# Weighing the last layer's modulation gate for the tokens only

## The chip, the cores and the metric

The kernel runs on one core of a Trainium2 chip. The metric is device time in microseconds for one execution, as the median of a few runs. The engines named below are TensorE (PE in the rows; PEld is its weight load), VectorE (DVE), ScalarE (ACT), GpSimd (POOL) and SyncE (SP), which issues most of the DMAs.

## The reference, cut to what matters

The reference runs one block and then a second block of two layers over the tokens (`x_lat`, 512 of them) and a context (`x_ctx`, 256 rows). Each of the two layers takes a shift, a scale and a gate from a modulation of a condition vector, once for the tokens (`c`) and once for the context (`c_ctx`):

```python
def modulation(cond, w, b):
    m = jax.nn.silu(cond) @ w + b
    return jnp.split(m, 3, axis=-1)
...
for i in range(DEPTH_2):                      # DEPTH_2 = 2
    update_ctx = i < DEPTH_2 - 1
    sh_l, sc_l, g_l = modulation(c, mod_w[i], mod_b[i])
    sh_c, sc_c, g_c = modulation(c_ctx, mod_w[i], mod_b[i])
    h_lat = rms_norm_2(x_lat, norm_g[i]) * (1.0 + sc_l[:, None, :]) + sh_l[:, None, :]
    h_ctx = rms_norm_2(x_ctx, norm_g[i]) * (1.0 + sc_c) + sh_c
    ...
    x_lat = x_lat + g_l[:, None, :] * y_lat
    if update_ctx:
        x_ctx = x_ctx + g_c * y_ctx
return rms_norm_2(x_lat, final_g)
```

In the last layer (`i` = 1) the context is not updated, so `g_c` of that layer enters no output. Its shift and scale for the context are used.

## The kernel before

**The modulation.** Each layer's 1024 x 3072 modulation weight is taken in 12 chunks of 256 columns (`MOD_COLS`), numbered m = 0 to 11. Chunks 0 to 3 are the shift, 4 to 7 the scale, 8 to 11 the gate; `MOD_LATE` is 8. A chunk is loaded by SP (`sp_mod`, L699) into one of two buffers `mod_raw`, as 128 partitions x 8 slices x 256 columns. `dve_weigh` (L1501 for the first slice, L1504 for the others) multiplies each slice by one value of the condition vector per partition and adds it to a running sum `mod_sum`, once for the tokens (n = 0) and once for the context (n = 1): 16 scalar_tensor_tensor instructions for a chunk. An instruction waits until the one that wrote the same running sum is done, which is the one before the last, as the two kinds alternate. `pe_product` (L1519) then sums over the partitions on PE: for each half of 128 columns and each kind it loads the sums as weights and streams a single column of ones, in float32; the trace shows two passes for each such matmul, so 8 for a chunk. `dve_mod_set` (L1526) adds the bias and writes two columns, tokens and context, into `modT`.

**Where the last layer's gate is made.** Chunks 0 to 7 of layer 1 are made far ahead. Chunks 8 to 11 are made during the output projection of layer 0 (job `wo2`, eight weight chunks, tiles u = 0 to 7 of 128 output features, each for 512 tokens and 256 context rows; `pe_even_out`, `dve_even_out`). On DVE, chunk 8 is weighed before tile 0's residual, and chunks 9, 10, 11 before those of tiles 2, 4 and 6 (`LATE_WEIGHED`), each behind `dve_mod_set` of the chunk before. On PE the products follow tiles 1, 3 and 5; the last stands inside tile 7, between its matmuls for the tokens and those for the context (`LATE_PRODUCT`, `late_product`). On DVE the last `dve_mod_set` stands ahead of tile 7's residual.

**What stands around it.** Every matmul of the projections is done as three (`mm3`, L787), with each operand split into a high and a low part. Weights come in 128 x 1024 chunks: SP loads into one of four places `raw`, ACT rounds the high part (`act_round`, L709), POOL subtracts it to get the low part `w_lo` (L768), PE waits for that, and SP reuses a place when `w_lo` of the chunk four earlier is done. For each `wo2` tile, DVE adds the gated product to the tokens (`dve_residual`, L2742) and to the context (L2747), ACT squares the tokens (L2728) and then rounds the weight chunk three further on, and DVE adds the squares (L1130). So the rounding of a later weight chunk waits, in ACT's order, behind DVE's residual of the tile. The rounding behind tile 7 is that of `u0`'s third chunk.

**After it.** `pe_odd_projections` sums the squares (L2824, L2828), waits for the `w_lo` of `u0`'s first three chunks, runs 10 matmuls whose result is not used (`pe_idle`, L793), spreads the norm's statistic (L1069), runs 6 more such matmuls, and starts job `u0` when DVE and ACT have applied the norm (L1113, L1093, L1106). `wo3`, the projection of layer 1, reads the gate for the tokens alone (`modT[:, layer, 16 + u, 0:1]`, with `ctx` False).

Of the kernel before, what the change touches and what calls it, by code (L numbers as in the profile page):

```python
# [17 lines left out]
DT = D_MODEL // P  # L18
# [134 lines left out]
MOD_LATE = 2 * D_MODEL // MOD_COLS  # L153
# [10 lines left out]
def build(nc, a):  # L164
    PE, ACTE, DVE, POOL, SP = nc.tensor, nc.scalar, nc.vector, nc.gpsimd, nc.sync
# [46 lines left out]
    def bank(b, n=512, off=0, parts=P):  # L212
        return ps[0:parts, b * 512 + off:b * 512 + off + n]

    def col(name, i=0):
        c = places[name] + i
        return cols[:, c:c + 1]
# [200 lines left out]
    act_chain, dve_chain = nc.alloc_semaphore("act_chain"), nc.alloc_semaphore("dve_chain")  # L418
    chained = dict(act=0, dve=0)
# [217 lines left out]
    def dve_step(ins):  # L637

        ins.then_inc(dve_chain, 1)
        chained["dve"] += 1  # L640
# [663 lines left out]
    def pe_first_projections():  # L1304
        pe_x()
        up_ = pe_gemm("up_", X, ready=lambda n, k: PE.wait_ge(*n_lo("h", k)))
        for _ in range(4):
            next(up_)
        pe_columns()
        next(up_)  # L1310
        next(up_)
        pe_lambda()
        run(up_)

        def with_mod(m0):
            def after(u):
                if u % 2 == 0 and m0 + u // 2 >= 0:
                    pe_product(0, m0 + u // 2)
            return after

        PE.wait_ge(*lam_summed("cols"))
        run(pe_gemm("q", X, after_tile=with_mod(-1)))
        run(pe_gemm("k", X, after_tile=with_mod(3)))
        run(pe_gemm_tokens("v", TOKENS["v"], after_pair=lambda p: pe_product(0, 7 + p)))
        pe_product(0, MOD_CHUNKS - 1)
# [13 lines left out]
    def dve_first_projections():  # L1339
        up_ = dve_copied("up_")  # L1340
        for _ in range(4):
            next(up_)
        dve_columns()
        run(up_)
        for b in range(CB):
            DVE.wait_ge(*rms("mem", b))
            DVE.reciprocal(statistics("mem")[1][:, b:b + 1], statistics("mem")[0][:, b:b + 1]).then_inc(*rstd.by("mem", b))
        dve_after()
        for m in range(MOD_CHUNKS):
            dve_weigh(0, m)  # L1350
            if m:
                dve_mod_set(0, m - 1)
        dve_mod_set(0, MOD_CHUNKS - 1)
# [132 lines left out]
    mod_flat = modT[:].rearrange("p l t c -> p (l t) c")  # L1486

    def mod_sum(layer, m):
        return mod_sums[layer][m % len(mod_sums[layer])]

    def dve_weigh(layer, m):
        DVE.wait_ge(mod_landed[m % 2], 16 * (layer * MOD_CHUNKS // 2 + m // 2 + 1))
        if m >= len(mod_sums[layer]):
            DVE.wait_ge(*product(layer, m - len(mod_sums[layer])))
        w = mod_raw[m % 2][:].rearrange("p (k n) -> p k n", k=DT)
        at = chained["dve"]
        for k in range(DT):
            for n in range(2):
                out, c = mod_sum(layer, m)[:, n, :], cond[:, k, n:n + 1]
                if k == 0:  # L1500
                    dve_step(DVE.scalar_tensor_tensor(out, w[:, k, :], c, zero1.to_broadcast([P, MOD_COLS]), ALU.mult, ALU.add))  # L1501
                else:
                    DVE.wait_ge(dve_chain, at + 2 * k + n - 1)
                    ins = DVE.scalar_tensor_tensor(out, w[:, k, :], c, out, ALU.mult, ALU.add)  # L1504
                    if (k, n) == (DT - 1, 1):
                        ins.then_inc(*weighed.by(layer, m))
                    else:
                        dve_step(ins)

    def mod_bank(layer, m):  # L1510
        return (7, 3)[m % 2] if layer == 1 and m >= MOD_LATE else 4 + m % 2

    def pe_product(layer, m):
        PE.wait_ge(*weighed(layer, m))
        if m >= 2:
            PE.wait_ge(*mod_set(layer, m - 2))
        for o in range(2):
            for n in range(2):
                ins = PE.matmul(bank(mod_bank(layer, m), 1, 2 * o + n), mod_sum(layer, m)[:, n, o * P:(o + 1) * P], ones[:, 0:1])  # L1519
        ins.then_inc(*product.by(layer, m))  # L1520

    def dve_mod_set(layer, m):
        DVE.wait_ge(*product(layer, m))
        for o in range(2):
            t = layer * 3 * DT + 2 * m + o
            ins = DVE.tensor_scalar(mod_flat[:, t, :], bank(mod_bank(layer, m), 2, 2 * o), col("mod_b_2", t), None, ALU.add)  # L1526
        ins.then_inc(*mod_set.by(layer, m))


# [565 lines left out]
    def dve_ffn():  # L2095
# [39 lines left out]
        for c in range(24):  # L2135
            u, kk = divmod(c, 3)
            if c % 2 == 0 and 4 <= c < 4 + 2 * MOD_LATE:
                dve_mod_set(1, c // 2 - 2)
            if c % 2 == 0 and c < 2 * MOD_LATE:
                dve_weigh(1, c // 2)  # L2140
            if c == 15:
                for b in range(CB):
                    DVE.wait_ge(*rms("c0", b))
                    DVE.reciprocal(statistics("c0")[1][:, b:b + 1],
                                   statistics("c0")[0][:, b:b + 1]).then_inc(*rstd.by("c0", b))
            if kk == 2:
                DVE.wait_ge(*freed_act("dn", u))
                if u < DT - 1:
                    dve_add_square("down", u)
# [650 lines left out]
    def dve_even_out():  # L2800
        run(dve_gated("ag", qT3["A"], ghi, glo, lambda u: u, silu_t, silu_t, ALL))
        run(dve_gated("bg", qT3["B"], ghi, glo, lambda u: 4 + u, silu_t, silu_t, ALL))
        dve_clear("layer")
        done = dve_residual("wo2", "layer", 0, True)
        for u in range(DT):
            for m, at in LATE_WEIGHED.items():
                if at == u:
                    if m:
                        dve_mod_set(1, MOD_LATE + m - 1)
                    dve_weigh(1, MOD_LATE + m)  # L2810
            if u == DT - 1:
                dve_mod_set(1, MOD_CHUNKS - 1)
            next(done)
# [466 lines left out]
```

## Time and profile before

| what | value |
|---|---|
| median of 3 runs | 1772.61 us (1768.92 to 1773.26) |
| profiled execution | span 1770.6 us from the first to the last instruction; what lies around the span is not shown apart |
| PE busy | 1716.5 us, 97% of the span, 9338 instructions |
| DVE busy | 998.6 us, 56%, 2024 instructions |
| ACT, POOL busy | 740.3 us, 42%; 621.2 us, 35% |
| mean granted clock of TensorE | 0.990 |

A group of rows states a start and a length in microseconds from the start of the span. In the chain that ended last, each piece is work, or a wait, that held up what came after it. A busy time is the sum of instruction lengths, which may overlap a little as the next begins while the last drains.

### The profile page before, as it was taken

Reading aid. Unit: us, or ns where it says so; the run is one execution under the profiler, and the core shown is the slowest. Engines: PE = TensorE matmul, PEld = TensorE weight load, DVE = VectorE, ACT = ScalarE, POOL = GpSimd, SP = SyncE. Lnnn points to the kernel's source line nnn. Section 1 sums busy time; section 2 is a strip of 40 time slices with the busy share of each in tenths; the row PEclk is TensorE's granted clock in tenths of the full one; section 3 lists DMA queues with packets and bytes.
Section 4 is the critical chain, followed back from the end, with each engine's and each line's share of the span. In section 5 each row is a group of like instructions: output and inputs, shape, how many; then the busy total and the mean of one; then the engine's idle time right before and its main releaser. Section 6 shows DMA issues by size and latency. Waiting matters only on the chain.

```text
span 1770.6 us, 24448 instructions
## 1 busy us (share of the span) xinstructions
PE 1716.5 (97%) x9338; PEld 1378.4 (78%) x9338; DVE 998.6 (56%) x2024; ACT 740.3 (42%) x1465; POOL 621.2 (35%) x272
## 2 busy tenths in 40 slices
PE   8999999899999999999999999999999999999997
PEld 6889777688888888888888876755568888896686
DVE  4799544542222455555695315666753667985563
ACT  5222354552333454444323441466753225225553
POOL 3776232252334454444464222100002233521142
PEclk9999999999999999999999999999999999999998
DMA  8566221132224223333563221100002442321031
GB/s 239 156 178 179 78 68 52 48 111 80 84 73 142 83 87 101 99 96 92 173 181 113 84 80 48 36 2 1 2 1 66 135 124 75 87 71 33 29 96 48
DMA packets 255154, 156.28 MB, mean 88 GB/s; under 512 B 6017, under 2 KB 250942, under 8 KB 255038
## 3 DMA queue, kind: packets, MB, share of 16 engines
q1 hardware_dynamic: 251518, 147.12, 28.5%
q10 hardware_dynamic: 3520, 7.60, 1.3%
q8 instruction: 75, 1.23, 0.3%
q14 instruction: 41, 0.34, 0.1%
HBM read 152.60 MB, written 2.10 MB: 87 GB/s over the span
## 4 chain that ended last, share of the span: by engine, by line
PE 89%; DVE 4%; ACT 3%; issue 2%; POOL 1%; DMA 1%; SPq 0%; ACTq 0%; DVEq 0%
PE ps L787 68%; PE ps L2423 4%; PE ps L2434 3%; PE ps L2455 3%; PE ps L1555 1%; PE ps L1519 1%; PE ps L1571 1%; POOL w_lo L768 1%; DMA mod_raw<-in_mod_w 1%; ACT w_hi L709 1%; PE ps L1563 1%; PE ps L2459 1%; PE ps L2171 1%; DVE pg L3132 0%; PE ps L1203 0%
## 5 line engine op out<-in xcount | busy, mean ns | idle before, releaser
L768 POOL TENSOR_TENSOR w_lo<-w_raw,w_hi 128x1024 fp32r<-128x1024 f32 (+1 forms) x220 | 565.2, 2574 | 1073.4 <-ACT w_hi L709 1073.0
L787 PE MATMUL ps<-h_hi,w_lo 128*128 128x512 f32 x1088 | 433.7, 399 | 10.5 <-DVE h_lo L1106 2.9
L787 PE MATMUL ps<-h_hi,w_hi 128*128 128x512 f32 x1088 | 424.7, 390 | 0.0
L787 PE MATMUL ps<-h_lo,w_hi 128*128 128x512 f32 x1088 | 424.4, 390 | 0.0
L787 PEld LDWEIGHTS ps<-h_hi,w_lo 128*128 128x128 f32 x1088 | 204.8, 188 | 59.9 <-issue 6.5
L709 ACT ACTIVATE w_hi<-w_raw 128x1024 fp32r<-128x1024 f32 (+1 forms) x220 | 228.7, 1045 | 39.8 <-PE ps L787 22.8
L787 PEld LDWEIGHTS ps<-h_hi,w_hi 128*128 128x128 f32 x1088 | 204.6, 188 | 43.9
L787 PEld LDWEIGHTS ps<-h_lo,w_hi 128*128 128x128 f32 x1088 | 204.8, 188 | 41.5 <-issue 1.4
L1504 DVE SCALAR_TENSOR_TENSOR mod_sums_odd<-mod_raw,small,mod_sums_odd 128x256 f32<-128x256 f32 x168 | 108.0, 714 | 0.0
L2511 ACT ACTIVATE probs<-probs,small 128x512 f32<-128x512 f32 (+3 forms) x128 | 93.3, 729 | 10.3 <-DVE small L2528 8.8
L2434 PE MATMUL ps<-ident,probs 128*128 128x128 f32 x528 | 84.0, 283 | 7.4 <-DVE probsT L2540 5.2
L2434 PEld LDWEIGHTS ps<-ident,probs 128*128 128x128 f32 x528 | 56.8, 141 | 40.7 <-issue 26.6
L2011 ACT ACTIVATE conv<-ps,cols 128x512 f32<-128x512 f32 x44 | 34.3, 779 | 127.3 <-DVE ps L2102 127.3
L1504 DVE SCALAR_TENSOR_TENSOR mod_sums<-mod_raw,small,mod_sums 128x256 f32<-128x256 f32 x168 | 83.9, 571 | 0.0
L2966 DVE SCALAR_TENSOR_TENSOR ps<-u_T,cols,ps 128x512 f32<-128x512 f32 x116 | 76.8, 744 | 0.0
L2490 ACT ACTIVATE probsT<-ps 128x256 f32<-128x256 f32 (+2 forms) x128 | 49.0, 383 | 65.5 <-PE ps L2434 63.4
L2102 DVE TENSOR_TENSOR ps<-ps,up_scale 128x512 f32<-128x512 f32 x44 | 30.7, 698 | 79.8 <-PE ps L787 76.0
L2540 DVE COPY probsT<-ps 128x256 f32<-128x256 f32 (+2 forms) x128 | 56.1, 439 | 34.6 <-PE ps L2434 33.8
L787 PE MATMUL ps<-f_hi,w_lo 128*128 128x512 f32 x176 | 71.1, 404 | 0.0
L787 PE MATMUL ps<-f_hi,w_hi 128*128 128x512 f32 x176 | 69.8, 396 | 0.0
L787 PE MATMUL ps<-f_lo,w_hi 128*128 128x512 f32 x176 | 69.2, 393 | 0.0
L787 PE MATMUL ps<-c_hi,w_lo 128*128 128x256 f32 x192 | 54.8, 285 | 0.0
(425 smaller groups left out, 3294.8 us busy)
## 6 DMA issues: line engine op xcount, KB each, us to landing
w_raw<-in_w_in SPq DMA_DIRECT2D x56, 512.0 KB, 5.3
mod_raw<-in_mod_w SPq DMA_DIRECT2D x24, 1024.0 KB, 5.4
w_raw<-in_w_up SPq DMA_DIRECT2D x44, 512.0 KB, 3.8
w_raw<-in_od_w_in SPq DMA_DIRECT2D x28, 512.0 KB, 3.8
w_raw<-in_ev_w_in SPq DMA_DIRECT2D x20, 512.0 KB, 3.7
w_raw<-in_w_down SPq DMA_DIRECT2D x16, 512.0 KB, 4.0
w_raw<-in_w_mem_kv SPq DMA_DIRECT2D x8, 512.0 KB, 3.9
w_raw<-in_w_attn_branch SPq DMA_DIRECT2D x8, 512.0 KB, 3.7
```

The source lines that it names most:

```text
L709: ACTE.activation(whi[:, p, 0:n], raw[:, p, 0:n], ACT.Copy).then_inc(*chunk_hi.by(c))
L768: POOL.tensor_tensor(wlo[:, p, 0:n], raw[:, p, 0:n], f(whi[:, p, 0:n]), ALU.subtract).then_inc(*chunk_lo.by(c))
L787: ins = PE.matmul(out, l, r, start=first and n == 0, stop=last and n == 2)
L1504: ins = DVE.scalar_tensor_tensor(out, w[:, k, :], c, out, ALU.mult, ALU.add)
L2011: ACTE.activation(w, bank(ring_bank("up", n)), ACT.Identity, scale=col("conv_w", t + 4 * FT), bias=col("conv_b", t)).then_inc(*ffn_id.by(n))
L2423: ins = PE.matmul(ps[:, pair_bank(s) * 512 + off:pair_bank(s) * 512 + off + w], u["q"][s], u["k"][s][:, at:at + w])
L2434: ins = PE.transpose(bank(b, P, k * P), probs[s][p % 2][:, at:at + P], ident[:])
L2455: PE.matmul(ps[s * HEAD:(s + 1) * HEAD, b * 512 + lo:b * 512 + hi], u0["v"](k, s), probsT[s][g % 2][:, k, lo:hi], start=n == 0, stop=n == ...
L2490: ACTE.activation(turned_to(probsT, p, s, part), bank(5, len(part) * P).rearrange("p (k n) -> p k n", n=P), ACT.Copy).then_inc(*p_copied_a ...
L2511: ins = ACTE.activation(S, S, ACT.Exp, bias=neg_max[:, s:s + 1], scale=-1.0, accum_out=total[:, s:s + 1])
L2540: DVE.tensor_copy(turned_to(probsT, p, s, part), bank(4, len(part) * P).rearrange("p (k n) -> p k n", n=P)).then_inc(*p_copied_dve.by(x_, ...
L2966: dve_step(DVE.scalar_tensor_tensor(so_far, src, wcol, so_far_, ALU.mult, ALU.add))
```

## The change

For chunks 8 to 11 of layer 1, `dve_weigh` computes the tokens' sum alone: 8 instructions instead of 16, each now waiting for the one directly before it. `pe_product` makes two matmuls instead of four, and `dve_mod_set` writes one column instead of two. Column 1 of the gate of layer 1 in `modT` is then never written. Chunks 0 to 7 of layer 1, all of layer 0, the DMAs, and the order of all else are as before.

```diff
+    def mod_kinds(layer, m):
+        return 1 if layer == 1 and m >= MOD_LATE else 2
+
     def dve_weigh(layer, m):
...
-        at = chained["dve"]
+        at, kinds = chained["dve"], mod_kinds(layer, m)
         for k in range(DT):
-            for n in range(2):
+            for n in range(kinds):
                 out, c = mod_sum(layer, m)[:, n, :], cond[:, k, n:n + 1]
...
-                    DVE.wait_ge(dve_chain, at + 2 * k + n - 1)
+                    DVE.wait_ge(dve_chain, at + kinds * (k - 1) + n + 1)
                     ins = DVE.scalar_tensor_tensor(out, w[:, k, :], c, out, ALU.mult, ALU.add)
-                    if (k, n) == (DT - 1, 1):
+                    if (k, n) == (DT - 1, kinds - 1):
                         ins.then_inc(*weighed.by(layer, m))
...
         for o in range(2):
-            for n in range(2):
+            for n in range(mod_kinds(layer, m)):
                 ins = PE.matmul(bank(mod_bank(layer, m), 1, 2 * o + n), mod_sum(layer, m)[:, n, o * P:(o + 1) * P], ones[:, 0:1])
...
-            ins = DVE.tensor_scalar(mod_flat[:, t, :], bank(mod_bank(layer, m), 2, 2 * o), col("mod_b_2", t), None, ALU.add)
+            kinds = mod_kinds(layer, m)
+            ins = DVE.tensor_scalar(mod_flat[:, t, 0:kinds], bank(mod_bank(layer, m), kinds, 2 * o), col("mod_b_2", t),
+                                    None, ALU.add)
```

## Rows read from the trace of the kernel before

**Rows 1.** The page's chain that ended last: shares of the span by engine.

```profile
PE 89%; DVE 4%; ACT 3%; issue 2%; POOL 1%; DMA 1%; SPq 0%; ACTq 0%; DVEq 0%
```

**Rows 2.** The chain in order of time, 1380 to 1560 us: start, length, engine, output, line, instructions.

```profile
1396.35 0.79 PE ps L1519 x8
...
1431.24 0.79 PE ps L1519 x8
...
1445.84 0.80 PE ps L1519 x8
...
1446.66 0.35 DVE mod_T L1526 x2
1447.01 0.67 DVE x_T L2742
...
1449.36 2.36 POOL w_lo L768
...
1451.96 3.71 PE ps L793 x10
...
1460.15 22.18 PE ps L787 x96
```

**Rows 3.** PE's timeline at the product of chunk 10: start, length, instruction.

```profile
1431.08 0.95 PE L1519 MATMUL ps<-ones,mod_sums 128*128 128x1 f32 x8
1431.88 0.47 PE L787 MATMUL ps<-g_hi,w_lo 128*128 128x512 f32 x1
1432.20 0.39 PE L787 MATMUL ps<-g_lo,w_hi 128*128 128x512 f32 x1
```

**Rows 4.** PE's timeline at 1482 us, another sum over partitions, of four passes.

```profile
1482.18 0.50 PE L1037 MATMUL ps<-ones,diag_c 128*128 128x1 f32 x4
1482.54 0.48 PE L787 MATMUL ps<-h_hi,w_lo 128*128 128x512 f32 x1
1482.86 0.39 PE L787 MATMUL ps<-h_lo,w_hi 128*128 128x512 f32 x1
```

**Rows 5.** PE's weight loads at the product of chunk 8.

```profile
1396.07 0.98 PEld L1519 LDWEIGHTS ps<-ones,mod_sums 128*128 128x128 f32 x8
```

**Rows 6.** DVE's timeline: chunk 11's weighing and the residual behind it.

```profile
1433.98 3.03 DVE L1501 SCALAR_TENSOR_TENSOR mod_sums_odd<-mod_raw,small 128x256 f32<-128x256 f32 x2
1436.93 5.62 DVE L1504 SCALAR_TENSOR_TENSOR mod_sums_odd<-mod_raw,small,mod_sums_odd 128x256 f32<-128x256 f32 x14
1442.48 0.74 DVE L2742 SCALAR_TENSOR_TENSOR x_T<-ps,mod_T,x_T 128x512 f32<-128x512 f32 x1
```

**Rows 7.** POOL's timeline beside chunk 11's weighing.

```profile
1434.11 2.62 POOL L768 TENSOR_TENSOR w_lo<-w_raw,w_hi 128x1024 fp32r<-128x1024 f32 x1 [3.97 <-ACT w_hi L709]
```

**Rows 8.** DVE's timeline: an instruction that waits for the one directly before it (L2714 for L2704).

```profile
1380.27 1.02 DVE L2704 SCALAR_TENSOR_TENSOR silu<-silu,ps 128x512 f32<-128x512 f32 x2 [4.46 <-ACT silu L2691]
1381.33 0.96 DVE L2714 SCALAR_TENSOR_TENSOR silu<-silu,q_B 128x768 f32<-128x768 f32 x1
```

**Rows 9.** All of L1504: shortest, median and longest in ns, first and last start.

```profile
L1504 DVE SCALAR_TENSOR_TENSOR mod_sums_odd<-mod_raw,small,mod_sums_odd x168: 471/473/2653, 46.1 to 1442.1; 128x256 f32<-128x256 f32 x168
```

**Rows 10.** Stretches: length, then busy us of PE, PEld, DVE, ACT, POOL, then PEclk, DMA share, GB/s.

```profile
1413.00:1431.00 18.00, 18.00 (x110) 16.00 (x110) 12.32 (x24) 3.17 (x4) 5.01 (x2) 1.00 0.40 117
1452.00:1453.00 1.00, 1.00 (x5) 0.84 (x6) 0.00 (x0) 0.99 (x2) 0.00 (x0) 0.99 1.10 382
1453.00:1454.00 1.00, 1.00 (x4) 0.81 (x3) 0.00 (x0) 0.91 (x1) 0.02 (x1) 0.50 1.02 394
1456.00:1457.00 1.00, 1.00 (x8) 1.00 (x8) 0.00 (x0) 0.00 (x0) 0.34 (x1) 0.80 0.01 3
```

**Rows 11.** Who waited for `w_lo`, whole span: us, times, longest.

```profile
PEld ps L787 <- POOL w_lo L768: 3.7, 3, 1.8
PE ps L793 <- POOL w_lo L768: 0.7, 1, 0.7
```

## The prediction

> **What bounds the kernel now.** I read the page's chain first, to see which engine's time is the kernel's time: PE carries 89% of it and DVE 4% [rows 1]. The change removes work from both, so the question is which of the removed pieces lie in that chain. The chain in order of time answers it: through the whole output projection `wo2` it is PE alone, and PE's four late products are pieces of it, 0.79 to 0.80 us each [rows 2]. The windows agree: between 1413 and 1431 us PE is busy 18.00 of 18.00 us, DVE 12.32 [rows 10]. None of DVE's weighing is in the chain. The chain leaves PE just once here: the last product ends, DVE sets the gate (0.35 us) and adds tile 7's residual, ACT squares it and rounds `u0`'s third weight chunk, POOL makes its low part (2.36 us from 1449.36), and only then do the unused matmuls of L793 start at 1451.96, after a PE wait of 0.7 us [rows 2, 11]. From there it runs on to `u0`'s first matmul at 1460.15 [rows 2].
>
> **PE's part: the term that counts.** In PE's timeline the product of chunk 10 takes from 1431.08 to the next projection matmul at 1431.88, so 0.80 us for 8 passes [rows 3]. Afterwards it has 4. The nearest row for that is another sum over partitions with the same shape, at 1482.18: 4 passes, next matmul at 1482.54, so 0.36 us [rows 4]. Both are followed by the same gap of 0.32 us to the second projection matmul [rows 3, 4], so nothing is hidden behind the group. The saving is 0.80 - 0.36 = 0.44 us for a product, 1.76 us for four. The other bound is plain halving: 4 x 0.40 = 1.6 us. I take 1.8, as the row of four passes is the same operation; the two ends differ by 0.2 us.
>
> One rule speaks against this saving. The eight weight loads of a product stretch over 0.98 us in the trace, one after another at about 0.11 us, as long as the product itself [rows 5]: they are not hidden. The Trainium skill (TensorE: Matmul & The Clock Gate, section "Architectural detail: the array is 16× 32×32, not 1× 128×128") says that TensorE's queue can pull weight loads ahead of matmuls still in flight; if that hid these loads behind the long projection matmuls, the product would give back little, which is a rival below. The measured 0.80 and 0.36 us decide for me.
>
> **Does all of it reach the end?** The first three products lie in an unbroken stretch of PE work, so each moves all that follows. The fourth stands between tile 7's token matmuls and its context matmuls, and two paths go on from it. PE's own path gets the 0.44 us directly. DVE's path gets it too, since `dve_mod_set` waits for that product and stands ahead of tile 7's residual in DVE's order; residual, square, rounding and `w_lo` follow. Both paths to L793 thus move by the same 1.8 us, and the wait of 0.7 us between them stays. After that everything up to the end waits for data that come out of this chain, and I see no clock of its own (a load started long before) that would hold it.
>
> **DVE's part: nothing, because PE covers it.** It loses 4 x 8 = 32 instructions. The 14 instructions of L1504 take 5.62 us, one 0.473: starts are (5.62 - 0.47) / 13 = 0.40 apart, so they overlap [rows 6, 9]. Afterwards each waits for the one right before it. The trace shows such a pair: L2704's two end at 1380.27 + 1.02 = 1381.29, L2714 starts at 1381.33 [rows 8], 0.04 us later. A step then costs 0.47 + 0.04 = 0.51 us instead of 0.40. Chunk 11 is weighed from 1433.98 to 1442.55 now, with POOL's `w_lo` at 1434.11 to 1436.73 keeping the second instruction back [rows 6, 7]. I expect the first at 1433.98, the second free at about 1436.6, and six more: end near 1436.6 + 7 x 0.51 = 1440.2, some 2.4 us sooner. Busy time falls by 32 x 0.47 = 15 us, 998.6 to about 983. Already now the weighing ends 3.3 us before its product starts on PE (1442.55 against 1445.84 [rows 2]), and the chain shows no wait of PE ahead of the other three products either, so nothing on the path waits for it. If that cover were gone, the 2.4 us would be PE's.
>
> What DVE's relief does move: tile 6's residual, now at 1442.48 right behind the weighing [rows 6], hence ACT's rounding and POOL's `w_lo` of `u0`'s second chunk, and SP's next loads, all sooner. Tiles 0, 2 and 4 likewise. PE does not wait for these, only for the third chunk's `w_lo`, which hangs on the last product. `dve_mod_set` on one column instead of two is taken as equal: its two instructions take 0.35 us [rows 2] and can save only a part of that once, on the last; bounds 0 to 0.1 us. No DMA is added or removed, and no queue gets a new wait; the only new waits are DVE's own on the instruction before, and behind them stand tile 0, 2, 4 and 6's residuals.
>
> **Sum.** 1770.6 - 1.8 = 1768.8 us of span. The median of the runs stands 2.0 us above the span of the profiled execution, so 1772.6 - 1.8 = 1770.8 us. That is 0.1%. The three runs of before differ by 4.3 us (0.25%), so anything within 0.3%, 5.3 us, counts as no change here.
>
> **Rivals.**
> (a) *The product's loads are hidden, or the gain is given back ahead of L793.* For it: PE waits there for POOL anyway. Against it: the loads are exposed [rows 5], and POOL's work itself hangs on the product. It would give 1772.6.
> (b) *DVE's relief reaches the path.* Sooner weights would take away the 0.7 us wait at L793 and at most all of the 3.7 us in which PE's loads wait for `w_lo` anywhere [rows 11]: 1770.8 - 0.7 - 3.7 = 1766.4 at the utmost. Against it: the wait at L793 is for the chunk that DVE's weighing does not touch, and most of the 3.7 us must lie elsewhere in 1770 us.
> (c) *TensorE's clock.* The granted clock is 0.99 at 1452, 0.50 from 1453, 0.80 in the stretch at 1456 [rows 10], so about 3.4 us at the 1.2 GHz level, right after the wait before L793. Without that stretch its work would take half, 1.7 us less: 1769.1. A second one like it, in `u0`, would cost 1.7: 1772.5. I hold the loss for likelier, as the change takes PE work away just ahead of that wait and leaves the wait as it is. The Trainium skill (same page, section "Part 1: The HAM clock gate (the "warmup" mystery)") has half rate as the default and activity as what lifts it; by that rule the change can only add to the low stretch.
> (d) *Slower: the chained weighing becomes the late one.* If each of the seven waiting steps took as long as the longest L1504 in the trace, 2.65 us [rows 9], a weighing would take 0.47 + 7 x 2.65 = 19.0 us. Chunk 11, started at 1433.98 [rows 6], would end at 1453.0 for a product that starts at 1445.84 [rows 2]: PE would wait 7.2 us there, and as much at each of the other three at the most, 29 us. With half of that as the estimate it gives 1770.8 + 14 = 1785, with all of it 1800. It decides from (1445.84 - 1433.98 - 0.47) / 7 = 1.6 us a step. Against it: the pair in [rows 8] costs 0.04 us beyond its length, and the long ones are those that met POOL's `w_lo`, of which one falls beside a weighing.
>
> **Chances.** Likeliest case 0.67, its own range 1770 to 1771.5 before the scatter of runs. (a) 0.08; (b) 0.07; (c) 0.15, two thirds of it loss; (d) 0.03. Of the likeliest, (a) and (c), nearly all lies within 0.3%; (b) and a chance low median give faster 0.06, (d) and a chance high one slower 0.05, and 0.89 for the same. The range takes the scatter in: the fastest run before less 1.8 is 1767.1, the slowest with the gain lost 1773.3, and the clock adds a part of 1.7 on either side: 1766.8 to 1774.0.
>
> **What would show it.** Right: L1519 with 16 fewer passes, the four products at about 0.36 us each, PE's last projection matmul of `wo2` and the `w_lo` before L793 both 1.8 us sooner, the PE wait there still about 0.7 us, `u0` starting at about 1458.4, DVE busy near 983 us. Wrong: a PE wait ahead of any of the four late products (then (d)), `u0`'s start moved by clearly more or less than 1.8 us (then (a) or (c), by the granted clock between 1449 and 1470), or a changed length from `u0` to the end (then (b), or something I have not seen).

## The result, and the profile after

| what | before | after |
|---|---|---|
| median of 21 runs each | 1768.91 us (1766.17 to 1776.92) | 1766.64 us (1764.23 to 1770.86) |
| mean of the same runs | 1769.43 us | 1766.74 us |
| ratio after / before | | 0.9985, interval 0.9979 to 0.9991 |
| profiled execution: span | 1770.6 us | 1765.6 us (its time: 1767.29) |
| mean granted clock in it | 0.990 | 0.995 |
| DVE busy; instructions | 998.6 us; 2024 | 974.1 us; 1992 |
| PE instructions | 9338 | 9322 |

The change made the kernel faster by 2.3 us by the medians (0.13%) and by 2.7 us by the means (0.15%; the ratios here lie near those of the means): within what the prediction called no change, and on the side it forecast. The path that it named was right. Its number was not: 1766.64 us lies below the range (1766.8 to 1774.0), mainly since the level to which the 1.8 us were applied was 3.7 us too high (1772.61 from three runs, 1768.91 from twenty-one).

The chain of the changed kernel in order of time, same columns and stretch as in [rows 2]:

```profile
1396.49 0.34 PE ps L1523 x4
...
1430.72 0.34 PE ps L1523 x4
1431.06 13.82 PE ps L787 x72
1444.88 0.35 PE ps L1523 x4
...
1445.25 0.34 DVE mod_T L1531 x2
1445.60 0.67 DVE x_T L2748
...
1447.95 2.36 POOL w_lo L768
...
1450.54 3.62 PE ps L793 x10
...
1458.75 22.21 PE ps L787 x96
```

Each product is a piece of 0.34 to 0.35 us where it was 0.79 to 0.80 [rows 2], and the same links follow in the same order. PE's timeline at the product of chunk 10 answers to [rows 3]:

```profile
1430.56 0.50 PE L1523 MATMUL ps<-ones,mod_sums 128*128 128x1 f32 x4
1430.92 0.48 PE L787 MATMUL ps<-g_hi,w_lo 128*128 128x512 f32 x1
1431.24 0.39 PE L787 MATMUL ps<-g_lo,w_hi 128*128 128x512 f32 x1
```

From 1430.56 to 1430.92 are the 0.36 us read ahead from [rows 4], and the next gap is 0.32 us again. DVE's and POOL's timelines at chunk 11 answer to [rows 6, 7]:

```profile
1433.46 0.48 DVE L1505 SCALAR_TENSOR_TENSOR mod_sums_odd<-mod_raw,small 128x256 f32<-128x256 f32 x1
1433.97 5.63 DVE L1508 SCALAR_TENSOR_TENSOR mod_sums_odd<-mod_raw,small,mod_sums_odd 128x256 f32<-128x256 f32 x7
1439.53 0.75 DVE L2748 SCALAR_TENSOR_TENSOR x_T<-ps,mod_T,x_T 128x512 f32<-128x512 f32 x1
```

```profile
1433.59 2.61 POOL L768 TENSOR_TENSOR w_lo<-w_raw,w_hi 128x1024 fp32r<-128x1024 f32 x1 [5.93 <-ACT w_hi L709]
```

The weighing takes 1433.46 to 1439.60, 6.1 us instead of 8.6, still with one meeting with POOL's `w_lo` in it.

**Where the span's 5.0 us come from.** Not from the change, for the most part. Of the two profiled executions I take the start of the last gated product on DVE as a common mark (1381.33 before [rows 8], 1381.49 after). From there to `u0`'s first matmul it is 78.82 us before (to 1460.15 [rows 2]) and 77.26 us after: 1.56 us. From `u0`'s first matmul to the end it is 310.45 us before and 306.85 after, 3.6 us less, though the change touches nothing there. In the changed kernel's second execution (below) it is 310.65. What differs there is the clock. Stretches of both kernels, columns as in [rows 10]; before:

```profile
335.00:340.00 5.00, 4.08 (x19) 2.81 (x20) 3.95 (x15) 2.45 (x9) 0.00 (x0) 0.68 0.00 0
1090.00:1095.00 5.00, 5.00 (x15) 3.55 (x14) 2.47 (x4) 0.00 (x0) 0.00 (x0) 0.66 0.00 0
1630.00:1635.00 5.00, 5.00 (x26) 4.33 (x26) 0.00 (x0) 0.01 (x1) 0.00 (x0) 0.55 0.01 3
```

after:

```profile
335.00:340.00 5.00, 3.48 (x23) 2.37 (x23) 3.36 (x12) 3.25 (x13) 0.00 (x0) 1.00 0.00 0
1090.00:1095.00 5.00, 4.87 (x16) 2.88 (x17) 2.99 (x5) 0.00 (x0) 0.00 (x0) 1.00 0.33 97
1630.00:1635.00 5.00, 5.00 (x41) 3.58 (x42) 2.06 (x7) 1.55 (x5) 0.00 (x0) 1.00 0.23 69
```

Two of these stretches lie long before anything that the change touches, and still one execution ran them partly at the 1.2 GHz level and the other at 2.4 GHz. A low stretch does not always cost time: by the starts of the same PE instructions in both traces, the one at 335 us moved the kernel before against the changed one by less than 0.1 us, the one at 1090 by 1.6 us, and by the common mark the two stand within 0.16 us of each other, as the changed kernel had a longer low stretch of its own at 1005 us. What a stretch costs on the path is seen in one group of matmuls of the odd layer, which the change leaves alone, in the chain of before and of after:

```profile
1628.52 4.72 PE ps L3034 x32
```

```profile
1627.46 3.47 PE ps L3040 x32
```

The same 32 matmuls take 4.72 us with the low clock in them and 3.47 us without. By the last long projection's start (1715.56 before, 1711.34 after) the distance is 4.2 us, of which 1.3 were there at 1561 us; the last 0.8 us come in the low clock at the end.

### The profile page after: what moved, and what is told of

Its sections match the earlier page's. It is cut to its first block, busy times and chain, and to the rows that moved or that the text cites. A ratio compares the mean times of both kernels' runs of the same rounds, so it can differ in the third digit from the quotient of the medians.

```text
span 1765.6 us, 24384 instructions
## 1 busy us (share of the span) xinstructions
PE 1708.4 (97%) x9322; PEld 1372.6 (78%) x9322; DVE 974.1 (55%) x1992; ACT 740.4 (42%) x1465; POOL 640.5 (36%) x272
## 4 chain that ended last, share of the span: by engine, by line
PE 85%; DVE 6%; issue 3%; ACT 2%; SPq 1%; POOL 1%; DMA 1%; ACTq 0%; DVEq 0%
PE ps L787 65%; PE ps L2429 4%; PE ps L2440 3%; PE ps L2461 3%; POOL w_lo L768 1%; PE ps L1561 1%; DVE mod_sums L1508 1%; PE ps L1577 1%; DVE mod_sums_odd L1508 1%; PE ps L1523 1%; SPq L1169 1%; ACT w_hi L709 1%; PE ps L1569 1%; PE ps L2465 1%; PE ps L2177 1%
## 5 line engine op out<-in xcount | busy, mean ns | idle before, releaser
L768 POOL TENSOR_TENSOR w_lo<-w_raw,w_hi 128x1024 fp32r<-128x1024 f32 (+1 forms) x220 | 584.8, 2663 | 1052.0 <-ACT w_hi L709 1051.8
L1508 DVE SCALAR_TENSOR_TENSOR mod_sums_odd<-mod_raw,small,mod_sums_odd 128x256 f32<-128x256 f32 x154 | 94.7, 683 | 0.5
L787 PE MATMUL ps<-w_lo,h_hi 128*128 128x256 f32 x192 | 54.8, 285 | 0.2
```

Source lines behind the costliest of these rows:

```text
L768: POOL.tensor_tensor(wlo[:, p, 0:n], raw[:, p, 0:n], f(whi[:, p, 0:n]), ALU.subtract).then_inc(*chunk_lo.by(c))
L787: ins = PE.matmul(out, l, r, start=first and n == 0, stop=last and n == 2)
```

## The experiments

Each ratio is to the kernel before on the same chip. Beside it stands the distance in the profiled execution from the mark on DVE to `u0`'s first matmul, which leaves out what the clock does elsewhere, and whether the granted clock was low between that mark and the end of `u0`'s first 96 matmuls.

| kernel | ratio, interval | distance | low clock |
|---|---|---|---|
| before | 1 | 78.82 | ahead of u0 |
| changed | 0.9985, 0.9979 to 0.9991 | 77.26 | ahead of u0 |
| changed, again | 0.9986, 0.9977 to 0.9994 | 77.07 | ahead of u0 |
| PE's part alone | 0.9983, 0.9974 to 0.9992 | 75.43 | none |
| DVE's part alone | 1.0001, 0.9991 to 1.0011 | 78.61 | ahead of u0 |
| products twice over | 1.0015, 1.0006 to 1.0024 | 80.79 | none |
| products four times over | 1.0100, 1.0085 to 1.0114 | 97.24 | behind three products, ahead of u0 |
| weighing twice as long | 1.0129, 1.0111 to 1.0146 | 102.65 | behind the products |
| ten unused matmuls ahead | 0.9981, 0.9972 to 0.9991 | 74.62 | none |
| three ahead | 0.9984, 0.9975 to 0.9993 | 74.11 | in u0 |
| none ahead | 0.9979, 0.9969 to 0.9988 | 74.11 | in u0 |
| five ahead, rounding later | 0.9984, 0.9975 to 0.9993 | 73.5 | none |

**PE's part alone.**

```diff
-            for n in range(2):
+            for n in range(mod_kinds(layer, m)):
                 ins = PE.matmul(bank(mod_bank(layer, m), 1, 2 * o + n), mod_sum(layer, m)[:, n, o * P:(o + 1) * P], ones[:, 0:1])
```

> The kernel before with the change in PE's part alone: two matmuls in each late product and one column written, while VectorE still weighs tokens and context (16 instructions a chunk). If the gain is PE's passes: the four products shrink from 0.80 to about 0.35 us each, weighing stays at 8.6 us, and the time falls by 1.8 us, a ratio of 0.9990. If the gain comes from VectorE's relief: 1.0000, with the products short all the same. If what was measured between the two kernels is only TensorE's clock, which differs from one execution to the next: 1.0000 on the mean, and each execution's time follows its mean granted clock, about 1.1 us for each 0.001.

Measured 0.9983 (0.9989 by the medians). The whole gain is there without any relief of DVE, whose weighing of chunk 11 stays at 8.6 us. Its chain:

```profile
1394.77 0.34 PE ps L1522 x4
...
1448.59 2.51 PE ps L793 x10
1451.10 0.91 PE ps L1069 x8
...
1455.19 22.18 PE ps L787 x96
```

The products are short. This execution also has no low clock ahead of `u0`: the ten unused matmuls and the spreading take 2.51 + 0.91 = 3.42 us, against 3.62 + 1.41 = 5.03 in the changed kernel's execution. That is 1.6 us for one low stretch here, close to the 1.7 of rival (c).

**DVE's part alone.**

```diff
-            for n in range(mod_kinds(layer, m)):
-                ins = PE.matmul(bank(mod_bank(layer, m), 1, 2 * o + n), mod_sum(layer, m)[:, n, o * P:(o + 1) * P], ones[:, 0:1])
+            for n in range(2):
+                ins = PE.matmul(bank(mod_bank(layer, m), 1, 2 * o + n), mod_sum(layer, m)[:, n % mod_kinds(layer, m), o * P:(o + 1) * P], ones[:, 0:1])
```

> The changed kernel with PE's part put back: VectorE weighs the tokens alone (8 instructions a chunk), but each late product has its four matmuls again; the two that the context had read the tokens' sums a second time, and their result is not used. If the gain is PE's passes: products of 0.80 us, a ratio of 1.0000 to the kernel before, with tile 6's residual and the low part of the second u0 chunk some 3 us sooner all the same and nothing behind them sooner. If VectorE's relief carries the gain: 0.9985. If only the clock: 1.0000.

Measured 1.0001 (1.0011 by the medians): 32 instructions less on DVE gain nothing that shows. The weighing is as short as in the changed kernel (chunk 11 from 1432.71 to 1438.87), the products are not:

```profile
1395.07 0.79 PE ps L1523 x8
...
1444.57 0.80 PE ps L1523 x8
```

**What a pass costs: products two and four times over.**

```diff
+        late = layer == 1 and m >= MOD_LATE
-        for o in range(2):
+        for o in [0, 1] * (4 if late else 1):
```

The second kernel has 2 in place of the 4.

> The kernel before with each of the four late products done four times over: 32 passes in place of 8, each repeat overwriting the same result. It measures what one pass costs on the path. If a pass costs what the rows say, (0.80 - 0.35) / 4 = 0.11 us, all of it on the path: 96 passes add 10.9 us, a ratio of 1.006. If TensorE hides the loads of such short matmuls behind the long ones, or the time is given back at the wait before the unused matmuls: less than half of that, 1.000 to 1.003.

> The kernel before with each late product done twice over, 16 passes in place of 8. Four times over cost 17.7 us where 10.9 were expected, and that trace has a low-clock stretch behind three of the four products. If the passes alone cost 0.11 us each: 32 passes, 3.5 us, 1.0020, and no low stretch between 1395 and 1450 us. If the clock falls behind products of 1.7 us as it does behind those of 3.5 us: up to 1.7 us more for each, 5 to 10 us, 1.003 to 1.006.

Four times over measured 1.0100, more than the passes can cost. The chain:

```profile
1396.28 4.58 PE ps L1520 x32
1400.87 18.62 PE ps L787 x96
1419.49 3.97 PE ps L1520 x32
1423.45 19.23 PE ps L787 x96
1442.69 3.46 PE ps L1520 x32
1446.15 15.54 PE ps L787 x72
```

and the stretches of the same execution around the first of them:

```profile
1396.00:1399.00 3.00, 3.00 (x27) 3.00 (x26) 1.84 (x3) 1.50 (x2) 1.88 (x1) 0.90 0.03 8
1399.00:1400.00 1.00, 1.00 (x6) 1.00 (x6) 0.00 (x0) 0.07 (x1) 0.85 (x1) 0.50 0.65 196
1400.00:1404.00 4.00, 4.00 (x13) 3.32 (x13) 3.09 (x9) 0.00 (x0) 1.51 (x1) 0.50 0.55 163
```

At the 2.4 GHz level 32 passes take 3.46 us, 0.108 each, as the rows had said: 4 x 2.67 = 10.7 us for the additional 96. The other 7 us go with the clock: it falls in or behind three of the four products, two of which take 4.58 and 3.97 us, and the projections behind them take 18.62, 19.23 and 15.54 us instead of 16.5 to 16.8 and 13.8. In this trace these pieces are 7.9 us too long together. Twice over has no low stretch in `wo2`, 1.0015 (1.1 to 4.2 us), against 3.5 expected, and its chain has products of 1.68 us:

```profile
1394.38 1.68 PE ps L1520 x16
1396.06 16.54 PE ps L787 x96
```

Twice over and PE's part alone are both without low clock up to `u0`, and differ by 48 passes: 80.79 - 75.43 = 5.36 us, 0.112 us a pass. The 16 passes that the change removes are 1.8 us by this.

**The weighing twice as long.**

```diff
+        order = (0, 1, 1, 1) if layer == 1 and m >= MOD_LATE else (0, 1)
...
-            for n in range(2):
+            for j, n in enumerate(order):
...
-                    DVE.wait_ge(dve_chain, at + 2 * k + n - 1)
+                    DVE.wait_ge(dve_chain, at + wrote[n])
```

`wrote[n]` is the count of the last instruction with the same n.

> The kernel before with each slice of the context weighed three times over in the late chunks: 32 instructions a chunk in place of 16, the context's sum (which nothing reads) being three times its value. It tests the cover of VectorE's weighing. Each slice then takes 0.40 + 0.40 + 0.52 + 0.52 = 1.84 us, a chunk 8.3 us more than before. If the cover is what the rows before say (3.3 us for chunk 11, 3.5 for chunk 8, about 6 for chunks 9 and 10), PE waits before all four late products, by about 5.0, 4.8, 2.3 and 2.1 us: some 14 us in all, a ratio of 1.008. If VectorE's work here is on the path as such: 33 us, 1.019. If it is covered whatever its length: 1.000.

Measured 1.0129, 22.8 us: the cover exists, it is finite, and beyond it PE pays. PE's timeline at the four products; the bracket is PE's wait and for whom:

```profile
1399.81 1.86 PE L1523 MATMUL ps<-ones,mod_sums 128*128 128x1 f32 x8 [4.86 <-DVE mod_sums L1506]
1422.29 1.05 PE L1523 MATMUL ps<-ones,mod_sums_odd 128*128 128x1 f32 x8 [1.92 <-DVE mod_sums_odd L1506]
1444.78 1.87 PE L1523 MATMUL ps<-ones,mod_sums 128*128 128x1 f32 x8 [3.30 <-DVE mod_sums L1506]
1467.28 1.59 PE L1523 MATMUL ps<-ones,mod_sums_odd 128*128 128x1 f32 x8 [4.94 <-DVE mod_sums_odd L1506]
```

PE waited 4.86, 1.92, 3.30 and 4.94 us, 15.0 together, for chunks 8 to 11, where 4.8, 2.3, 2.1 and 5.0 were expected. The other 7.8 us or so go with the clock, which is low behind the waits in that trace; this was not tried by itself.

**The changed kernel again, in company with the next three.**

> The changed kernel itself, timed beside the kernel before on one chip with the three below. If the gain is PE's passes alone: 4 x 0.45 = 1.8 us, a ratio of 0.9990. If something else adds to it: the 2.3 us of the first comparison or more, 0.9987 or below, also at an equal mean clock. If an execution's time is set by how many low-clock stretches it has: both kernels' executions fall on one line of time against mean granted clock, about 1.1 us for each 0.001, 1.8 us apart.

Measured 0.9986. The executions of a kernel do lie along a line of time against mean granted clock, with a scatter of about 1 us around it. Pooled over every run with a recorded clock (before; and the three kernels with short products and nothing else moved on PE: changed, changed again, PE's part alone):

| mean granted clock | before: runs, mean us | short products: runs, mean us | difference |
|---|---|---|---|
| 0.991 | 15, 1771.20 | none | |
| 0.992 | 11, 1770.15 | 12, 1768.12 | 2.0 |
| 0.993 | 29, 1768.14 | 6, 1766.15 | 2.0 |
| 0.994 | 19, 1767.76 | 21, 1765.75 | 2.0 |

Seven runs at other clocks are left out of the rows. A run's time moves by 1.1 to 1.3 us for each 0.001, and at an equal clock the short products are worth 2.0 us, with a standard error of 0.2. The three kernels are not alike, though: the changed kernel alone comes to 1.5, 1.7 and 1.8 us in the three rows, close to the 1.76 forecast for it, and PE's part alone to 3.0 and 2.6 us in the two rows where it has several runs (4 and 6).

Part of that gap lies outside the span, and the runs show how much: a run's time exceeds its span by 1.31 us on the mean before (76 runs, 1.25 to 1.38) and by 1.36 with PE's part alone (1.26 to 1.43), but by 1.71 with the change (32 runs, 1.62 to 1.81) and by 1.68 with DVE's part alone (1.64 to 1.73). So DVE's part adds 0.4 us around the span; why, no run shows. In the spans themselves, by the means on one chip each, the changed kernel is 2.9 us shorter than before, PE's part alone 2.9 us and DVE's part alone 0.05 us, with standard errors of about 0.6.

**Is the stretch ahead of `u0` improvable?** The ten unused matmuls need only `u0`'s first chunk, yet wait for its third.

```diff
         views = [chunk_views(first_chunk["u0"] + u) for u in range(U0_FIRST)]
-        for u in range(U0_FIRST):
+        PE.wait_ge(*chunk_lo(first_chunk["u0"]))
+        wait_bank("u0", 0)
+        pe_idle(10, views[0][0].rearrange("p k n -> p (k n)"), 0)
+        pe_spread("hx1", 5)
+        for u in range(1, U0_FIRST):
             PE.wait_ge(*chunk_lo(first_chunk["u0"] + u))
             wait_bank("u0", u)
-        pe_idle(10, views[0][0].rearrange("p k n -> p (k n)"), 0)
-        pe_spread("hx1", 5)
```

The others have 3, 0 and 5 in place of the 10.

> The changed kernel with the ten unused matmuls and the spreading of the statistic ahead of the wait for the low parts of u0's second and third chunk; the wait follows them. If the wait before the unused matmuls is on the path: they start 0.7 us sooner and all behind them too, 1.8 + 0.7 = 2.5 us in all, 0.9986. If that wait of PE is also what lets the clock fall there: the low stretch goes as well in most executions, 1.6 us more, 0.9977. If the wait costs nothing: 0.9990, as the changed kernel.

> As the one above with three unused matmuls in place of ten. The statistic is ready about 0.5 us after the sums, so three at 0.23 us fill the time to it. If the ten are dead time on the path: 7 of them at 0.23 to 0.42 us go, 1.6 to 2.9 us, with the 0.7 and the 1.8 a gain of 4.1 to 5.4 us, 0.9977 to 0.9970. If they earn their time by keeping the clock up for u0: the low stretch moves into u0's first matmuls and takes 1.7 us back, 0.9980 to 0.9986.

> As the one above with none of the ten: PE waits for the statistic, some 0.5 us. If the unused matmuls are dead time: the time of the version with three within 0.3 us. If they hold the clock: the low stretch comes sooner and is longer than with three, and u0's first matmuls run at the 1.2 GHz level, 0 to 1.7 us slower than with three.

With ten ahead the wait of 0.7 us is gone from PE, and in the profiled execution the low clock with it; the distance is 4.2 us shorter than before, where 1.8 + 0.7 + 1.6 = 4.1 were expected for that:

```profile
1449.19 0.89 PE ps L2834 x8
1450.09 2.40 PE ps L793 x10
1452.48 0.91 PE ps L1069 x8
...
1456.58 22.20 PE ps L787 x96
```

With three and with none `u0` starts 0.5 us sooner still, but the chain meets two other things, here with three:

```profile
1454.47 2.15 DVE h_lo L1106
1456.66 23.67 PE ps L787 x96
```

```profile
1458.00:1459.00 1.00, 1.00 (x4) 0.81 (x3) 1.00 (x3) 0.51 (x2) 0.00 (x0) 0.50 0.87 261
```

DVE's `h_lo` meets POOL's `w_lo` of `u0`'s fourth chunk and takes 2.15 us instead of 1.10, and `u0`'s 96 matmuls take 23.67 us instead of 22.2, as the low stretch now lies in them. All three are faster than the kernel before, and none is clear of the changed kernel: the intervals overlap throughout. The low stretch ahead of `u0` is worth its 1.6 us where it happens, but it is one of several in an execution, and the runs with ten ahead have no higher mean clock (0.9932) than the changed kernel's (0.9933).

> The changed kernel with five unused matmuls and the spreading ahead of the wait, and the rounding of u0's fourth chunk on ScalarE moved behind the first two tiles of the norm. In the versions with three and none, that rounding and POOL's low part of the chunk met the norm's first tile (its low part took 2.1 us instead of 1.1), and the clock fell in u0. If the meeting was what held them: u0 starts 1.2 us sooner than with ten ahead, 0.9975. If the low clock follows the missing unused matmuls: a low stretch in u0 takes 1.5 us back, 0.9984.

```diff
-        act_round(first_chunk["u0"] + 3)
-        act_apply("hx1", hhi, shift(1, 0))
+        act_apply("hx1", hhi, shift(1, 0), lambda t: t == 2 and act_round(first_chunk["u0"] + 3))
```

Measured 0.9984 (0.9975 to 0.9993), the value that was expected if the low clock came back. It did not, in the profiled execution: `u0` starts 1.1 us sooner than with ten ahead, close to the 1.2 expected, and there is no low clock. But the meeting only moved, to the norm's third tile, and the chain then runs through DVE's norm instead of PE:

```profile
1457.26 2.40 DVE h_lo L1106
...
1467.95 10.49 PE ps L787 x45
```

From the mark to the end of `u0`'s first 96 matmuls it is 96.98 us (1381.46 to 1478.44), with ten ahead 96.81 (1381.96 to 1478.77): what the start gains is given back on DVE.

## Why the prediction was right on the path and wrong in its number

- **The path.** Right. PE's late products are on it, DVE's weighing is not: one part alone gives 0.9983, the other 1.0001. Rival (b) is excluded as far as the runs resolve, 0.1%, and in the chains PE's wait ahead of the unused matmuls is the same 0.7 us with DVE's part alone.
- **PE's term, 1.8 us.** Right in size: 0.80 and 0.36 us a product, 0.112 us a pass between two executions with the same clock. Rival (a) is out: four weight loads of the product that is left still stretch over 0.53 us, and doubling the passes doubles the product. The rule of the Trainium skill (TensorE: Matmul & The Clock Gate, section "Architectural detail: the array is 16× 32×32, not 1× 128×128") that weight loads can be pulled ahead accounts for 0.17 us of a product here at the most, the 0.53 less the product's 0.36.
- **It reaches the end whole.** Nearly: 1.56 and 1.75 us in the two profiled executions of the changed kernel. In the first, the projection behind the first product took 16.78 us where before it had 16.54; as PE's part alone has 16.54 there too, and the changed kernel's second execution 16.53, I do not put that on the change. PE's wait ahead of the unused matmuls stayed at 0.7 us, as forecast.
- **DVE's part.** Nothing on the path within the span, as forecast; the 0.4 us that it adds around the span were not seen, as the sum took what lies there as fixed. The weighing's length came out too (6.2 us by the steps, 6.1 measured), with 0.52 us for a step that waits on the one before it (seven in 3.61 us for chunk 8) where 0.51 was read from [rows 8]. DVE's busy time fell by 24.4 us to 974.1 where 15 were forecast, but this figure differs between executions of the same DVE work: 988.7 to 998.6 us in four with the whole weighing, 974.1 to 981.8 in three with the halved one, and their means are 15.6 apart. So the 15 holds, and a single pair could not show it. The cover of 3.3 us was right for chunk 11 (PE's wait of 4.94 us under the longer weighing, 5.0 expected); rival (d) never came near, as neither profiled execution of the changed kernel has a PE wait ahead of a late product.
- **The level: this step failed.** "The median of the runs stands 2.0 us above the span of the profiled execution, so 1772.6 - 1.8 = 1770.8 us." The profiled execution and the median of three were both taken as the kernel's level. With more runs the level is 1768.9. From there the forecast saving gives 1767.1, inside the range; the measured gain of 2.3 us, 0.5 more than forecast, takes it to 1766.64. Nor do the 2.0 us describe one execution: what lies around the span is 1.31 us, so that the median and the profiled span came from different runs. The profile had the means to see it: a mean clock of 0.990, while the kernel before has 0.9927 on the mean over 76 runs, and three runs 4.3 us apart. At 1.1 us for each 0.001 the profiled execution stands some 3 us above the mean for its clock alone (an estimate from these runs). The range was then built around that level ("the fastest run before less 1.8 is 1767.1"), with one of three runs as its lower end, and ended 0.16 us above the result.
- **Rival (c) was priced once instead of several times.** It looked at the low stretch ahead of `u0` alone. The same profile has low stretches at 335, 885, 1005, 1090, 1630 and 1760 us; their number and length differ from execution to execution, and the cost with the place: nothing at 335, 1.6 us at 1090, 3.2 us for the longer one at 1630. Time against mean clock says that this is most of what spreads the runs. The loss held likelier in (c) did not come: the stretch ahead of `u0` was there in both profiled executions of the changed kernel, no larger than before.

**What stays open.** The kernels with short products had a higher mean clock than before in these runs, 0.9933 (44 runs) against 0.9927 (76 runs), a difference of 0.0006 with a standard error of 0.0002. That is worth some 0.7 us, and is the part of the gain beyond what an equal clock gives (2.5 us by the means of these runs). Whether the change makes low stretches rarer, or the sessions differed, the runs don't settle: the products four times over show that work of this kind can be followed by a fall, as PE was busy in all 3.00 of 3.00 us and the clock went to 0.50, but the products twice over have no lower clock than before (0.9935 in 11 runs). The Trainium skill's rule (TensorE: Matmul & The Clock Gate, section "Part 1: The HAM clock gate (the "warmup" mystery)") that activity lifts the clock let me expect the opposite sign, since the change takes PE work away. The sign measured is the other one.

## What to carry to other kernels

Read from the chain which part of an edit lies on the path, and price it by the nearest row of the same operation: a row of four passes elsewhere in the same trace gave the gain to a few hundredths of a microsecond a product. Before applying a gain to a level, look at the mean granted clock of the profiled execution and at the spread of the runs; if the runs spread by more than the edit is worth, as here (4.3 us in three runs against 1.8), forecast the difference and give the level the whole spread. And a saving on an engine under cover is worth nothing on the path, while work added there is paid as soon as it exceeds the cover.

## What the runs showed of the hardware that was not expected

- A row of short passes (128x1, float32, two passes a matmul) is followed by a fall of the granted clock to 0.50 although PE's records show it busy throughout: in one profiled execution, in or behind three of four products of 3.5 us and more; in the others, behind none of those of 1.7 us or 0.8 us.
- A scalar_tensor_tensor of 128x256 starts 0.40 us after the one before if it does not wait for it, and 0.52 us after if it does. So the records, 0.47 us long, overlap where an instruction does not wait for the one directly before it, and that wait costs 0.12 us. The Trainium skill (VectorE: DVE Perf Modes, section "The DRAIN you can't avoid") has the next operation start when the pipe is empty and one that is not held start earlier, and reports copies for which a semaphore after each cost nothing. The overlap agrees with the second part; the cost of the wait differs from that of the copies.
- What lies around the span of an execution is not the same for two kernels that differ by 32 instructions on DVE: 1.31 us with them and 1.7 without, in ranges that do not touch. The cause is open.
